# Where two triangular constants come from, and who sums the squares of a gated norm

**Profiler page.** The page is one execution under the profiler, slowest core; times in us unless marked ns, Lnnn a source line. Parts: engine busy times, 40 slices in busy tenths (PEclk is TensorE's granted clock), DMA queues, the critical chain, the costliest instruction groups (busy, mean ns, idle before and its releaser), DMA issues. The chain is left out here.

```text
span 837.7 us, 12031 instructions; the slowest of 8 cores (828.3 to 837.7 us)
## 1 busy us (share of the span) xinstructions
PE 759.4 (91%) x4636; PEld 661.8 (79%) x4636; DVE 618.0 (74%) x1042; ACT 353.8 (42%) x632; POOL 209.4 (25%) x150
## 2 busy tenths in 40 slices
PE   3889879999998999779799999799997999999994
PEld 3757668999887888668688888698796778777993
DVE  2679896999999999987797775334464777667456
ACT  3334454366346532432332331344343854557331
POOL 3320022100673640010110110177465900004000
PEclk9989999999999999899999999699899999999997
DMA  8830013212333343120101100176246000011731
GB/s 247 234 112 14 13 39 96 69 52 76 117 126 102 102 133 122 61 64 27 57 20 52 39 10 17 35 260 211 85 136 232 26 1 14 13 53 49 274 132 54
DMA packets 37705, 74.86 MB, mean 89 GB/s; under 512 B 5136, under 2 KB 16304, under 8 KB 35856
## 3 DMA queue, kind: packets, MB, share of 16 engines
q1 hardware_dynamic: 24032, 54.06, 20.4%
q10 hardware_dynamic: 13616, 20.04, 7.3%
HBM read 59.54 MB, written 14.54 MB: 88 GB/s over the span
## 5 line engine op out<-in xcount | busy, mean ns | idle before, releaser
L675 PE MATMUL PS<-x_xh,w_wh 128*128 128x512 f32 (+3 forms) x416 | 157.4, 378 | 6.2 <-DVE x_xl L1046 4.3
L675 PE MATMUL PS<-x_xl,w_wh 128*128 128x512 f32 (+3 forms) x416 | 154.5, 371 | 0.0
L675 PE MATMUL PS<-x_xh,w_wl 128*128 128x512 f32 (+3 forms) x416 | 154.0, 370 | 0.0
L1013 POOL TENSOR_TENSOR w_wl<-w_raw_w_raw,w_wh 128x512 fp32r<-128x512 f32 (+1 forms) x54 | 75.5, 1405 | 206.4 <-ACT w_wh L787 203.7
L1136 DVE TENSOR_SCALAR_CACHE_REDUCE spare_spare<-index_S,all_few 128x2048 bf16<-128x2048 f32 (+1 forms) x66 | 99.3, 1542 | 0.0
L675 PEld LDWEIGHTS PS<-x_xh,w_wh 128*128 128x128 f32 (+1 forms) x416 | 79.4, 191 | 21.2 <-issue 3.5
L675 PEld LDWEIGHTS PS<-x_xl,w_wh 128*128 128x128 f32 (+1 forms) x416 | 79.1, 190 | 14.3 <-issue 0.8
L675 PEld LDWEIGHTS PS<-x_xh,w_wl 128*128 128x128 f32 (+1 forms) x416 | 79.5, 191 | 12.9 <-issue 0.3
L948 ACT ACTIVATE PS<-index_S,all_few 128x1920 f32<-128x1920 f32 (+1 forms) x33 | 61.6, 1867 | 64.7 <-DVE all_few L1145 49.5
L1076 DVE SCALAR_TENSOR_TENSOR state_acc<-raw_raw,all_par,state_acc 128x512 f32<-128x512 f32 (+2 forms) x117 | 83.0, 710 | 4.2
L675 PE MATMUL PS<-own_xo_h,w_wh 128*128 128x272 f32 (+2 forms) x200 | 61.4, 307 | 16.4 <-DVE own_xo_l L1037 12.9
(11 more groups left out here) (367 smaller groups left out, 1893.9 us busy)
## 6 DMA issues: line engine op xcount, KB each, us to landing
w_raw_w_raw<-in_w_cols SPq DMA_DIRECT2D x50, 256.0 KB, 3.4
w_raw_w_raw<-in_w_cols SPq DMA_DIRECT2D x16, 512.0 KB, 3.8
out_raw_raw<-in_w_out SPq DMA_DIRECT2D x8, 1024.0 KB, 5.3
x_raw_x_raw<-in_x_T SPq DMA_DIRECT2D x2, 2048.0 KB, 15.1
raw_sp<-staged_st ACTq DMA_DIRECT2D x12, 256.0 KB, 2.1
raw_raw<-raw_sp ACTq DMA_DIRECT2D x8, 257.5 KB, 3.1
v_sp<-staged_st ACTq DMA_DIRECT2D x8, 256.0 KB, 2.1
k_raw_k_raw<-k_sp SPq DMA_DIRECT2D x2, 1024.0 KB, 6.7
```

Of the source, the lines that this page charges most:

```text
L675: last = mm(PS[0:cols, i % 4, 0:w], weight_of(blk, a)[:, kt, 0:cols], x_of_tokens(x, kt, c0, w), start=(kt == 0 and n == 0), stop=(kt == K ...
L1013: gp.tensor_tensor(weight_of(blk, 1)[:, kk, :], raw_part, high_part, ALU.subtract).then_inc(w_lo, 1)
```

**Starting point.**

| what | value |
|---|---|
| time, median of 3 runs | 842.09 us (840.32 to 843.88) |
| the profiled execution's own time | 839.5 us |
| its span, slowest core | 837.7 us |
| spans of the 8 cores | 828.3 to 837.7 us |
| mean granted clock of TensorE, by core | 0.959 to 0.973 |
| busy share: TensorE, VectorE, ScalarE, GpSimd | 91%, 74%, 42%, 25% |

**Task.**

```python
def ssd_scan(x, dt, a_neg, bm, cm, s0, q_len):
    ...
    acum = jnp.cumsum(a, axis=2)
    causal = jnp.tril(jnp.ones((q_len, q_len), dtype=bool))
    seg = acum[:, :, :, None] - acum[:, :, None, :]
    decay = jnp.exp(jnp.where(causal[:, :, None, None], seg, -jnp.inf))
    ...

def ssd_branch(z, xbc, dt_raw, conv_prev, ssm_prev, q_len,
               conv_w, conv_b, dt_bias, a_log, d_skip, norm_w):
    ...
    g = y.reshape(B, L, D_SSM) * jax.nn.silu(z.astype(F32))
    g = g.reshape(B, L, N_SSD_GROUPS, D_SSM // N_SSD_GROUPS)
    g = g * lax.rsqrt(jnp.mean(g * g, axis=-1, keepdims=True) + RMS_EPS)
    ...
```

**Change tried.** The two loads of triangular constants are dropped. `upto` is made by VectorE as ones minus the kept tile `b.after` (1 where the row is greater than the column), and the mask as `b.after` times -1e30. ScalarE rounds the first weight before its logarithm instead of after it. The squares of the first tile and of the decode tile are taken before `own(13)`, and GpSimd sums those columns before the last weight's remainder. The columns of the second tile are not summed by GpSimd: TensorE multiplies each of the four slices of a group with ones and accumulates them in PSUM. The second key's rounding follows the squares.

```diff
-                sp.dma_start(upto[:, :], ins["c_upto"]).then_inc(u_in, 16)
-                sp.dma_start(later[:, :], ins["c_later"]).then_inc(u_in, 16)
                 sp.dma_start(dsk[:, :], ins["d_skip"].partition_broadcast(P)).then_inc(d_in, 16)
...
                     if n == 0:
-                        pe.wait_ge(u_in, 32)
+                        pe.wait_ge(upto_made, 1)
...
                     for g in range(2):
                         to = PS[:, place(f"M{g}"), 0:OWNW]
-                        pe.wait_ge(summed, 2)
-                        mm(to, b.ones[:, :], sq[:, 4 * g, :], start=True, stop=True)
+                        pe.wait_ge(squared, 2)
+                        for f in range(4):
+                            mm(to[:, P:OWN], b.ones[:, :], sq[:, 4 * g + f, P:OWN], start=(f == 0), stop=(f == 3))
+                        pe.wait_ge(summed, 4)
+                        for cols in (slice(0, P), slice(OWN, OWNW)):
+                            mm(to[:, cols], b.ones[:, :], sq[:, 4 * g, cols], start=True, stop=True)
...
+                high(0)
                 ac(b.ldt[:], b.ldt[:], ACT.Ln).then_inc(ln_ready, 1)
-                for k in range(NSW):
+                for k in range(1, NSW):
                     high(k)
...
                 ac(za_mid[:, 0:4, :], za_mid[:, 0:4, :], ACT.Silu)
-                own(13)
-                act.wait_ge(k_in[1], 16)
-                act.wait_ge(y_skipped, NTI)
-                key_high(1)
                 act.wait_ge(yd_ready, 2 * NTI)
                 act.wait_ge(gated, NTI - 1)
                 ac(sq[:, :, 0:P], b.mix[:, 0:DS // P, 0:P], ACT.Square)
-                ac(sq[:, :, OWN:], b.mix[:, 0:DS // P, OWN:], ACT.Square)
+                ac(sq[:, :, OWN:], b.mix[:, 0:DS // P, OWN:], ACT.Square).then_inc(squared, 1)
+                own(13)
                 act.wait_ge(gated, NTI)
                 ac(sq[:, :, P:OWN], b.mix[:, 0:DS // P, P:OWN], ACT.Square).then_inc(squared, 1)
+                act.wait_ge(y_skipped, NTI)
+                key_high(1)
                 own(14)
                 own(15)
...
                 low(14)
-                low(15)
                 pool.wait_ge(squared, 1)
                 by_group = sq[:].rearrange("p (g f) c -> p g f c", g=2)
-                gp.tensor_tensor(by_group[:, :, 0:2, :], by_group[:, :, 0:2, :], by_group[:, :, 2:4, :], ALU.add
-                                 ).then_inc(summed, 1)
-                pool.wait_ge(summed, 1)
-                gp.tensor_tensor(by_group[:, :, 0, :], by_group[:, :, 0, :], by_group[:, :, 1, :], ALU.add
-                                 ).then_inc(summed, 1)
+                for cols in (slice(0, P), slice(OWN, OWNW)):
+                    gp.tensor_tensor(by_group[:, :, 0:2, cols], by_group[:, :, 0:2, cols], by_group[:, :, 2:4, cols],
+                                     ALU.add).then_inc(summed, 1)
+                pool.wait_ge(summed, 2)
+                for cols in (slice(0, P), slice(OWN, OWNW)):
+                    gp.tensor_tensor(by_group[:, :, 0, cols], by_group[:, :, 0, cols], by_group[:, :, 1, cols],
+                                     ALU.add).then_inc(summed, 1)
+                low(15)
...
+                v.tensor_tensor(upto[:, :], b.ones[:, :], b.after[:, :], ALU.subtract).then_inc(upto_made, 1)
                 v.tensor_copy(identb[:, :], b.ident[:, :]).then_inc(consts, 1)
-                dve.wait_ge(u_in, 32)
-                v.tensor_copy(laterb[:, :], later[:, :]).then_inc(consts, 1)
+                v.tensor_scalar(laterb[:, :], b.after[:, :], -BIG, None, ALU.mult).then_inc(consts, 1)
```

More of the change, by code:

```diff
@@ L1389, in stage_ssd @@
         identb, laterb, repb = r("identb", [P, P], BF16), r("laterb", [P, P], BF16), r("repb", [NT, P], BF16)
-        upto, later = r("upto", [P, P]), r("later", [P, P])
+        upto = r("upto", [P, P])
         few = r("few", [P, 4])
@@ L1426, in sems @@
             return [sem(n) for n in names]
-        c_in, st_in, d_in, z_in, u_in, nw_in = sems("c_in", "st_in", "d_in", "z_in", "u_in", "nw_in")
+        c_in, st_in, d_in, z_in, upto_made, nw_in = sems("c_in", "st_in", "d_in", "z_in", "upto_made", "nw_in")
         k_in, dist_in = sems("k_in0", "k_in1"), sems("dist_in0", "dist_in1")
```

**Outcome.** The edit saved 0.92% of the run time.

| kernel | median us | lowest to highest |
|---|---|---|
| before | 842.09 | 837.63 to 845.23 |
| changed | 833.71 | 828.63 to 837.70 |

The ratio is 0.9908 (95% interval 0.9879 to 0.9937), a gain of 7.7 us by the ratio, between 5.3 and 10.2.

The account below looks back on a forecast made before the run. TensorE was taken to pace the state-space stage between its two ends, where it waits. Start 0.4, barrier 2.7 and attention logits 0.8 sum to 3.9 us, 842.09 to 838.2 us, range 836.0 to 841.0.

Parts of the forecast that it names:

- The mechanism: State-space stage's two ends: TensorE's waits, for the second constant and for GpSimd's sums, go; attention logits then start without idle.
- the 2.7 us at the end: Stage's end: 4.22 us wait plus four matmuls of 1.23, together 5.45, replaced by 2.7 of TensorE work, saving 2.7.
- the 0.4 us at the start: Stage's start: TensorE no longer idles 0.40 us for the second triangular constant; 0.4 us carried through the stage TensorE paces.
- The gain in the attention stage: First attention logits: full speed shortens the first piece some 1.3 us; 0.8 counted, as VectorE also needs the gate store.
- The way to the other side: Later in the longer dense stretch: clock falls, half-speed TensorE work costs more than waits gave, 846.5 us; slower 0.04.

**Why the prediction was wrong.**

The prediction was 3.9 us of gain, 0.4 at the stage's start and 2.7 and 0.8 at its end, with a range of 836.0 to 841.0 us. Measured were 833.71 us against 842.09, ratio 0.9908 (0.9879 to 0.9937). The mechanism was the forecast one, but two terms of the sum were too small, the 2.7 us at the end (measured 3.5) and the 0.4 us at the start (measured 1.1), and the range was too narrow to hold the result.

**The main cause of the gain** is the end of the state-space stage. There TensorE waited 4.2 us for GpSimd's sums of squares, and around that wait its granted clock fell from 1.00 to 0.50 (from 2.4 to 1.2 GHz), so that the work behind it ran slow. With that part of the change alone, the stretch from the last projection to the first attention logits fell from 6.66 to 3.16 us in the mean of the cores, the attention stage became 0.65 us shorter, and the kernel took 835.71 us against 841.19, ratio 0.9923 (0.9899 to 0.9947). The start's part alone gave 839.90 us, ratio 0.9991 (0.9969 to 1.0013).

**One step that failed: the wait at the start, 0.4 us.** It was read as the idle time in front of the first multiplication with `upto` (the triangular constant that was loaded), on the profiled core. Two things were wrong with that. First, that core entered the stage at half clock (granted 0.50), so its work ahead of the wait took 3.2 us instead of 1.7 and covered most of it. On core 1 of the same trace, which came in at full clock, the wait was four times as long (timeline, TensorE):

```profile
532.79 0.61 PE L1548 MATMUL PS<-kept_bc 128*128 128x128 f32 x4
535.01 0.40 PE L1552 MATMUL PS<-all_a,ssd_upto 128*128 128x16 f32 x2 [1.60 <-DMA ssd_later<-in_c_later]
```

Over the eight cores it was 0.1 to 2.5 us, 1.2 in the mean. Second, idle time is not what is saved when the wait goes. It begins at the modelled end of the matmul before, although the next could have started ahead of that end: in the changed kernel the multiplication with `upto` starts at 544.60 us on core 2, before the modelled end of the one ahead of it (543.75 and 1.06 us). On cores that came in at half clock, where the idle time in front of it was 0 to 1.9 us, 0.6 in the mean, the stretch from the stage's first transposition to its first projection became 1.0 us shorter with the constants made on chip (4.58 to 3.59, 20 and 24 cores). On cores at full clock the idle time was 1.9 us in the mean and the stretch became 1.7 us shorter (4.10 to 2.42, 10 and 8 cores), as TensorE next stood 0.34 us waiting for GpSimd's remainder of the first weight. In the mean of the kernel before and of the changed one the stretch fell from 4.25 to 3.16, that is 1.1 us, not 0.4.

**The other step that failed, and the larger in microseconds: the 2.7 us at the end. The new work was priced right, what it replaced was not.** The 24 instructions that sum the last tile and add the early sums were estimated at 2.7 us and took 2.75. But the four matmuls that they replace were taken at the 1.23 us of the profiled core. On five of the eight cores the clock had already fallen when they ran (core 1, timeline, and its stretch from there on):

```profile
636.01 2.15 PE L1649 MATMUL PS<-sq_sq,all_ones 128*128 128x272 f32 x4 [4.21 <-POOL sq_sq L1869]
```

```profile
636.00:642.00 6.00, 5.70 (x12) 3.95 (x13) 0.50 (x1) 3.54 (x5) 3.14 (x1) 0.50 0.39 109
```

So the barrier came 3.5 us earlier in the mean, not 2.7. The fall of the clock is due to TensorE's idle time: in a run of the kernel before in which 34 matmuls read by nobody filled the wait, which itself stayed, the four took 1.15 to 1.16 us on all eight cores, the attention logits started 0.6 us earlier, and the stretch from them to the output stage became 0.8 us shorter in the mean. The Trainium skill, in TensorE: Matmul & The Clock Gate, section HAM oscillation — how this bites in real kernels, tells of a kernel in which waits for a transfer between groups of matmuls put the array back to its half clock, so that the work behind each wait starts slow. The traces of this case agree, with another engine's sums in place of the transfer: in the kernel before, the granted clock fell on all eight cores around the 4.2 us wait, and in the changed one on none.

**The gain in the attention stage was right in kind and a little too large.** Foreseen were 0.8 of the 1.3 us that a full clock saves on the first logits, since VectorE must also see the store of the gates land. The 1.3 was about right: where the wait was filled with idle work, VectorE began 1.8 us behind the first logits matmul on six of eight cores, and 3.0 in the mean of the kernel before. The gain of the whole change came to 0.55 us (125.91 to 125.36), and VectorE's first row there after the change names that store as what ended its wait, 4.54 us.

**The way to the other side did not come about.** It was that the clock falls later, in the longer dense stretch, for 846.5 us, a price worked out from no row. The granted clock was 1.00 from the last quarter of the stage into the attention logits on every core of both traces of the changed kernel. In the middle of the stage the clock fell on every core, before and after. In the kernel before with the wait filled, it fell on one core after the logits had begun.

**What stays open.** From the first transposition of the stage to the output stage, the traces show 5.6 us, and the changed kernel measured again beside its parts gained 5.9 us (837.12 against 841.19, ratio 0.9930, 0.9902 to 0.9958). Averaged over all cores instead of the slowest one, this repetition gave 6.1 us (standard error 0.9). The first measurement is 7.7 us by its ratio, between 5.3 and 10.2; it does not contradict these, and no row explains the difference. The end alone gained 5.2 us in the same mean over the cores (standard error 0.4), and its own two stretches, up to the first logits and from there to the output stage, show 3.5 and 0.65, together 4.15; the rest is open. The edits inside a part were not run apart: at the start the constants made on chip and the first weight rounded earlier, at the end the early sums by GpSimd and the last tile's sums by TensorE. It is not settled either whether the projections themselves gain: kernels with the constants made on chip took 96.0 us from first to last projection (32 cores), those with loaded ones 96.9 (30 cores), but single cores of either lie at the same few times, 94.4 to 98.5 us, by how long the clock fell in the middle. With TensorE kept busy in the wait at the start, the two cores that came in at full clock kept it there and still took 96.1 us.

**What to carry to other kernels.**

A wait on one core of a many-core program is one sample: read the same instruction on all cores, beside the clock at which each came to it, before it is priced, for a core at half clock hides a wait behind its slow work. Price a removed wait by the distance between starts, not by the idle time alone, look for the next wait behind it, and add what runs at half clock behind it on the cores where the clock falls. Where a helper engine sums, sum early what is ready early, and let the engine that needs the result do the last part itself if it would otherwise stand idle.

**What the runs showed of the hardware that was not expected.**

The clock fell around single waits of no more than 1.6 to 2.5 us, on all four cores of the kernel before that came in at full clock. TensorE had also stood idle for 1.59 us at the barrier ahead of the stage's first transposition, with 1.7 us of transpositions and small matmuls between the two waits, so the second wait alone is not shown to be enough. Over all traces with nothing in that wait, eleven cores came in at full clock in front of loaded constants: six ran their first 6 us of projections at a mean granted clock of 0.72, after waits of 1.6 to 2.5 us, and five did not fall to half clock there, after waits of 1.5 to 2.1 us. Of the eight with constants made on chip, which had the idle time at the barrier but no second wait, none fell. The level at which a core enters the stage was not the kernel's: with only the start's part changed, all eight cores entered at half clock in one trace and six of eight in the next one of the same kernel.
